# A depthwise convolution on TensorE: Toeplitz columns copied to be adjacent, a layer norm placed earlier, and loads in another order

### Which function is being tuned?

```python
n = rms_norm(x, norm1_g)
z = n @ w_in                                  # 1024 -> 6144: u, v, a, g, ga, gb
# A: spatial gating, a full 128x128 matrix over positions for each of 8 heads
v = layer_norm(gelu(z_v), sg_ln_g, sg_ln_b)
y_a = (gelu(z_u) * (W_s v + b_s)) @ w_a_out
# B: GLU, centred depthwise convolution over positions (31 taps, 1024 channels), LayerNorm, silu
h = z_a * sigmoid(z_g)
h = depthwise_conv(h, cv_dw_w, cv_dw_b)       # y[s, c] = sum_k h[s + k - 15, c] w[k, c] + b[c]
y_b = silu(layer_norm(h, cv_ln_g, cv_ln_b)) @ w_b_out
h = x + (sigmoid(z_ga) * y_a + sigmoid(z_gb) * y_b) @ w_o
# then h + w_down(gelu(dwconv3(n2 w_g)) * (n2 w_u)), and a final rms_norm
```

### Which lines change?

A block's taps are copied by ScalarE, in three parts, from `toe` into one buffer `toc`, where a channel's 96 columns are adjacent. The matmul reads 128 columns from there (the last 32 belong to the next channel or are zero; their results in PSUM rows 96 to 127 are not read). To make room `ut` has four buffers and no longer five, and `yo` is a ring of twelve half-tile pieces, stored in halves. The norm of the first three row groups of stage three runs in slots 3 to 9 of the last tile, with rows of its own in the small statistics tiles, and its silu in slots 10 to 12. At the start of stage three VectorE does the products ahead of the norm, and SyncE issues the convolution's rows of tile 1 ahead of x and w_o, and n and the rows of the fourth group ahead of w_a_out and w_b_out.

```diff
-        ut = [al("ut%d" % i, [128, T]) for i in range(5)]
+        ut = [al("ut%d" % i, [128, T]) for i in range(4)]
-        yo = [al("yo%d" % i, [128, 8, T], BF16) for i in range(2)]
+        yo = al("yo", [128, 12, T], BF16)
+        toc = al("toc", [128, 3 * (ST // 3) + 32 * ST], BF16)
...
+        PARTS = ((0, 10, 0), (10, 10, 10 * ST + 32), (20, 12, 20 * ST + 64))
+        toff = lambda c: c * ST + (0 if c < 10 else 32 if c < 20 else 64)
...
                 def conv(g):
                     b, c0, n = CG[g]
                     if c0 == 0:
-                        pe.wait_ge(*TOE[b % 2].upto(b))
+                        pe.wait_ge(*A.upto(("toc", b, 0)))
+                        if b == 0:
+                            pe.wait_ge(*V.upto("toc0"))
...
+                    if c0 in (10, 20):
+                        pe.wait_ge(*A.upto(("toc", b, c0 // 10)))
+                    h = hwin[b // 4 % 2]
...
-                        ins = pe.matmul(pb[0:ST, k * 86:(k + 1) * 86], lhsT=w[:, :, c0 + k], rhs=h[:, :, b % 4 * 32 + c0 + k], start=True, stop=True)
+                        ins = pe.matmul(pb[:, k * 86:(k + 1) * 86], lhsT=toc[:, toff(c0 + k):toff(c0 + k) + 128], rhs=h[:, :, b % 4 * 32 + c0 + k], start=True, stop=True)
...
+                def toe_cols(b, k):
+                    c0, n, off = PARTS[k]
+                    if k == 0:
+                        act.wait_ge(*TOE[b % 2].upto(b))
+                    if b:
+                        act.wait_ge(*P.upto(("conv", 7 * (b - 1) + (1, 3, 6)[k])))
+                    act.activation(out=toc[:, off:off + n * ST].rearrange("p (c m) -> p c m", c=n),
+                                   in_=toe[b % 2][:, :, c0:c0 + n].rearrange("p m c -> p c m"), func=AF.Copy).then_inc(*A.step(("toc", b, k)))
...
+                        if t == 0 and m > 12:
+                            toe_cols(0, m - 13)
+                        for g in CONV.get(16 * t + m, ()):
+                            if g % 7 in (1, 3, 6) and g // 7 + 1 < 32:
+                                toe_cols(g // 7 + 1, (1, 3, 6).index(g % 7))
+                        if t == N - 1 and m in (10, 11, 12):
+                            silu(0, m - 10)
...
+                dve.wait_ge(*P.upto(("g", N - 1, 1, 3)))
+                dve.wait_ge(*HGST[0].upto(N - 2))
+                dve.wait_ge(*HGST[1].upto(N - 1))
+                for (c0, n, off) in PARTS:
+                    dve.memset(toc[:, off + n * ST:off + n * ST + 32], 0.0).then_inc(*V.step("toc0"))
...
                         if t == N - 1:
-                            if m == 9:
+                            if m == 3:
                                 dve.wait_ge(*REP3.upto("all"))
                                 ln_a(0, 0)
-                            elif m in (11, 13):
-                                ln_b(0, (m - 11) // 2); ln_a(0, (m - 9) // 2)
-                            elif m == 15:
+                            elif m in (5, 7):
+                                ln_b(0, (m - 5) // 2); ln_a(0, (m - 3) // 2)
+                            elif m == 9:
                                 ln_b(0, 2)
...
                     for ob in range(8):
+                        prod_a(t, ob)
+                        if ob:
+                            prod_b(t, ob - 1)
                         if t + 1 < N:
                             if ob % 2 == 0:
                                 ln_a(t + 1, ob // 2)
                             else:
                                 ln_b(t + 1, ob // 2)
-                        prod_a(t, ob)
-                        if ob:
-                            prod_b(t, ob - 1)
...
                 def load_toe(b):
                     if b > 1:
+                        sp.wait_ge(*A.upto(("toc", b - 2, 2)))
                         sp.wait_ge(*V.upto(("conv", 7 * (b - 1) - 1)))
...
                 for i, (w, src, c0) in enumerate(((wGA, wb_g, 0), (wGB, wb_g, D), (wA, wb_a, 0), (wB, wb_b, 0))):
                     sp.dma_start(out=w[:], in_=wcols(src, 0, 8, c0, D)).then_inc(*W3[i].step("w", 16))
-                load_nt("s3", 0, ("u", N - 2, 7))
-                load_cr(0, 3)
+                    if i == 1:
+                        load_nt("s3", 0, ("u", N - 2, 7))
+                        load_cr(0, 3)
+                load_cr(1, 0); load_cr(1, 1)
                 load_nt("s3", 1, ("u", N - 1, 7))
...
                 load_cbo(0)
+                load_cr(1, 2)
                 for j in range(4):
                     load_x(0, j)
...
                 sp.dma_start(out=wO[:], in_=wcols(wb_o, 0, 8, 0, D)).then_inc(*W3[4].step("w", 16))
-                for j in range(3):
-                    load_cr(1, j)
```

More of the change, by code:

```diff
@@ L125, in build_nc @@
         mhalf = al("mhalf", [128, 4]); ss = al("ss", [128, 8]); ms = al("ms", [128, 8]); rstd = al("rstd", [128, 8])
-        bst = al("bst", [128, 4, 2, 6]); mv = al("mv", [128, 4, 2]); vr = al("vr", [128, 4]); vrs = al("vrs", [128, 4])
+        bst = al("bst", [128, 8, 2, 6]); mv = al("mv", [128, 8, 2]); vr = al("vr", [128, 8]); vrs = al("vrs", [128, 8])
         s13 = ExitStack()
@@ L250, in program @@
             ZERO, WPT = cnt("zero_stored"), cnt("taps_stored")
-            NTST, HGST, NTL, YST = pair("nt_stored"), pair("hg_stored"), pair("nt_landed"), pair("ya_stored")
+            NTST, HGST, NTL, YST = pair("nt_stored"), pair("hg_stored"), pair("nt_landed"), pair("ya_stored", 3)
             HW, TOE, CRST = pair("hwin_landed"), pair("toe_landed"), pair("conv_stored")
@@ L343, in conv @@
                     if c0 == 0:
-                        pe.wait_ge(*TOE[b % 2].upto(b))
+                        pe.wait_ge(*A.upto(("toc", b, 0)))
+                        if b == 0:
+                            pe.wait_ge(*V.upto("toc0"))
                         if b % 4 == 0:
                             pe.wait_ge(*HW[b // 4 % 2].upto(b // 4))
-                    h, w = hwin[b // 4 % 2], toe[b % 2]
+                    if c0 in (10, 20):
+                        pe.wait_ge(*A.upto(("toc", b, c0 // 10)))
+                    h = hwin[b // 4 % 2]
                     pb = bank(P8, ("conv", g))
                     for k in range(n):
-                        ins = pe.matmul(pb[0:ST, k * 86:(k + 1) * 86], lhsT=w[:, :, c0 + k], rhs=h[:, :, b % 4 * 32 + c0 + k], start=True, stop=True)
+                        ins = pe.matmul(pb[:, k * 86:(k + 1) * 86], lhsT=toc[:, toff(c0 + k):toff(c0 + k) + 128], rhs=h[:, :, b % 4 * 32 + c0 + k], start=True, stop=True)
                     ins.then_inc(*P.step(("conv", g)))
@@ L528, in silu @@
                         act.wait_ge(*CBT.upto(t - 1))
+                    if (t, j) == (0, 0):
+                        act.wait_ge(*V.upto(("vhat", N - 1, 3)))
                     act.wait_ge(*V.upto(("ln", t, j)))
                     act.activation(out=sr[:, j, :], in_=cr[(4 * t + j) % 3][:], func=AF.Silu).then_inc(*A.step(("sr", t, j)))
+                def toe_cols(b, k):
[6 more added lines that the diff above has]
+                                   in_=toe[b % 2][:, :, c0:c0 + n].rearrange("p m c -> p c m"), func=AF.Copy).then_inc(*A.step(("toc", b, k)))
                 act.wait_ge(*V.upto(("rows", N - 1, 2)))
@@ L545, in prog_act @@
                             n = 8 * t + hd
-                            if n > 4:
-                                act.wait_ge(*G.upto(("ya", (n - 5) // 8, (n - 5) % 8)))
+                            if n > 3:
+                                act.wait_ge(*G.upto(("ya", (n - 4) // 8, (n - 4) % 8)))
                             act.wait_ge(*P.upto(("u", t, hd)))
[L549 to L552, removed]
+                            act.activation(out=ut[n % 4][:], in_=P8.of(("u", t, hd))[:], func=AF.Gelu_apprx_tanh).then_inc(*A.step(("u", t, hd)))
+                        if t == 0 and m > 12:
[5 more added lines that the diff above has]
+                            silu(0, m - 10)
                 def gate(t, ob):
@@ L717, in ln_a @@
                     for half in range(2):
-                        dve.bn_stats(out=bst[:, j, half, :], in_=c[:, half * T:(half + 1) * T]).then_inc(*V.step(("bst3", t, j, half)))
+                        dve.bn_stats(out=bst[:, 4 + j, half, :], in_=c[:, half * T:(half + 1) * T]).then_inc(*V.step(("bst3", t, j, half)))
                     dve.wait_ge(*V.now())
-                    dve.bn_aggr(out=mv[:, j, :], in_=bst[:, j, :, :].rearrange("p a b -> p (a b)")).then_inc(*V.step(("mv3", t, j)))
+                    dve.bn_aggr(out=mv[:, 4 + j, :], in_=bst[:, 4 + j, :, :].rearrange("p a b -> p (a b)")).then_inc(*V.step(("mv3", t, j)))
                     dve.wait_ge(*V.now())
-                    dve.tensor_scalar(out=vr[:, j:j + 1], in0=mv[:, j, 1:2], scalar1=EPS, scalar2=None, op0=ALU.add).then_inc(*V.step(("vr3", t, j)))
-                    dve.scalar_tensor_tensor(out=c[:], in0=c[:], scalar=mv[:, j, 0:1], in1=lg_rep[:], op0=ALU.subtract, op1=ALU.mult).then_inc(*V.step(("lna", t, j)))
```

(23 more changed lines are left out.)

### Where does the old version spend its time?

How to read it: one execution, slowest core, us unless ns; L and a number is a source line. 1 busy time by engine, 2 the same in 40 slices (tenths; PEclk the granted TensorE clock), 3 DMA queues, 4 the chain that set the end, 5 groups by cost and what they waited for, 6 DMA issues and landing times.

```text
span 4193.6 us, 65087 instructions; the slowest of 8 cores (4173.0 to 4193.6 us)
## 1 busy us (share of the span) xinstructions
PE 4083.6 (97%) x22538; PEld 2246.1 (54%) x22538; DVE 2073.9 (49%) x3834; ACT 1478.3 (35%) x2369; POOL 775.3 (18%) x888
## 2 busy tenths in 40 slices
PE   6999999999979999999999999999999999999999
PEld 3444456666634444444444555555566665555555
DVE  2222245555554645455544555555555555555554
ACT  3444422222234444443433333333333333333333
POOL 1111122232333434343433000000000000000000
PEclk9999999999989999999999999999999999999999
DMA  8668566757496767777663811111101111111110
GB/s 189 161 164 172 143 162 187 206 179 217 153 249 145 192 153 191 156 185 154 179 164 112 237 51 51 51 52 41 40 28 46 52 51 51 51 51 51 51 37 30
DMA packets 488656, 507.14 MB, mean 121 GB/s; under 512 B 387154, under 2 KB 408658, under 8 KB 475824
## 3 DMA queue, kind: packets, MB, share of 16 engines
q1 hardware_dynamic: 438720, 331.71, 30.8%
q0 software_dynamic: 49616, 171.27, 14.8%
HBM read 336.25 MB, written 196.67 MB: 127 GB/s over the span
## 4 chain that ended last, share of the span: by engine, by line
PE 94%; DMA 2%; SPq 1%; DVE 1%; issue 1%; ACT 1%; POOL 0%; ACTq 0%; DVEq 0%; POOLq 0%
PE pb L273 65%; PE pb L455 14%; PE pb L274 9%; PE pb L350 4%; PE pb L287 1%; DMA toe<-wpt 0%; SPq L1057 0%; PE pb L338 0%; DMA VT<-norm_g 0%; ACT nT L486 0%; DMA cr<-crs 0%; SPq L1130 0%; DMA n2s<-n2r 0%; ACT sig L504 0%; DVE hgr L659 0%
## 5 line engine op out<-in xcount | busy, mean ns | idle before, releaser
L818 DVE SCALAR_TENSOR_TENSOR cc<-pb,FT,cc 128x257 f32<-128x257 f32 (+1 forms) x1408 | 583.6, 477 | 408.8 <-ACT cc L590 407.5
L273 PE MATMUL pb<-n2w,wgt 128*128 128x257 bf16 x4928 | 641.4, 274 | 2.6 <-DVE actf L840 2.6
L455 PE MATMUL pb<-wdn,actf 128*128 128x512 bf16 x2816 | 610.4, 379 | 0.0
L273 PE MATMUL pb<-n2w,wvl 128*128 128x512 bf16 x2464 | 593.9, 381 | 3.2 <-DVE cc L818 3.2
L273 PEld LDWEIGHTS pb<-n2w,wgt 128*128 128x128 bf16 x4928 | 482.8, 98 | 139.5 <-issue 3.4
L455 PEld LDWEIGHTS pb<-wdn,actf 128*128 128x128 bf16 x2816 | 275.7, 98 | 332.1
L885 POOL TENSOR_TENSOR rstd<-ms,mhalf 128x1 f32<-128x1 f32 (+1 forms) x144 | 88.4, 614 | 1739.9 <-DVE ms L878 1315.9
L588 ACT ACTIVATE cc<-pb,FT 128x256 f32<-128x256 f32 x352 | 198.4, 564 | 512.3 <-PE pb L274 512.3
L273 PEld LDWEIGHTS pb<-n2w,wvl 128*128 128x128 bf16 x2464 | 241.6, 98 | 223.3 <-issue 5.8
L873 DVE TENSOR_TENSOR hr<-pb,hr 128x512 f32<-128x512 f32 x128 | 88.5, 692 | 420.3 <-PE pb L455 420.3
L992 POOL TENSOR_TENSOR merged<-gA,gB 128x512 bf16<-128x512 f32 x128 | 203.3, 1588 | 389.3 <-DVE gB L777 389.1
(11 more groups left out here) (133 smaller groups left out, 5549.5 us busy)
## 6 DMA issues: line engine op xcount, KB each, us to landing
crs<-cout SPq DMA_DIRECT2D x16, 2064.0 KB, 14.2
nT<-nts SPq DMA_DIRECT2D x32, 1024.0 KB, 10.2
xr<-x SPq DMA_DIRECT2D x64, 512.0 KB, 6.5
hs<-xr POOLq DMA_DIRECT2D x64, 512.0 KB, 5.4
hr<-hs SPq DMA_DIRECT2D x64, 512.0 KB, 3.5
out<-hr POOLq DMA_DIRECT2D x64, 512.0 KB, 3.0
xb<-x SPq DMA_DIRECT2D x15, 2048.0 KB, 16.7
toe<-wpt SPq DMA_DIRECT2D x32, 768.0 KB, 7.4
```

The source lines that it names most:

```text
L273: pe.matmul(ps, lhsT=lhsT(kb), rhs=rhs(kb), start=(kb == 0), stop=False)
L455: ins = pe.matmul(pb[:], lhsT=actf[:, (NFB * t + fb) % NA, j * 128:(j + 1) * 128], rhs=wdn[fb // 8][:, fb % 8, half * T:(half + 1) * T], s ...
L818: dve.scalar_tensor_tensor(out=c[:, a:b], in0=ps[:, lo:lo + b - a], scalar=w, in1=c[:, a:b], op0=ALU.mult, op1=ALU.add).then_inc(*V.step(key))
```

### How long did it take before?

| What | Value |
|---|---|
| time, median of 3 runs | 4193.69 us |
| the profiled execution: time, span of its slowest core | 4194.68 us, 4193.6 us |
| busy share of the span: TensorE, VectorE, ScalarE, GpSimd | 97%, 49%, 35%, 18% |
| convolution matmuls, first and last start | 582.8 us, 1134.8 us |
| 600 to 800 us: busy TensorE, VectorE, ScalarE, GpSimd | 197.84, 110.21, 44.30, 63.19 us |
| 600 to 800 us: share of the DMA engines, rate | 0.61, 180 GB/s |
| load of a block's taps, issue to landing, min / median / max | 4.8 / 7.4 / 12.5 us |
| TensorE waits for taps, total and times | 5.0 us, 2 |
| 1200 to 1245 us: TensorE busy, granted clock, share of the DMA engines | 23.98 us, 0.78, 1.01 |

### What was predicted before the run?

The prediction took TensorE, busy nearly without a gap in the second of four stages, as the bound there. Its sum was 4193.7 - 103 (pace) - 18 (change to stage three) + 100 (stalls) = about 4173 us, range 4095 to 4245.

### What happened to the run time?

The edit cost 2.5% of the run time.

The changed kernel took 4305.26 us (median of 4, 4299.04 to 4307.62) against 4195.84 us before: a ratio of 1.0251, with a 95% interval of 1.0236 to 1.0266. It is slower by about 2.5%, 110 us; forecast were 4173 us, in a range that ended at 4245.

The account below looks back on a forecast made before the run.

Parts of the forecast that it names:

- The first step: Stage two: with adjacent weights the 1,024 convolution matmuls come near 0.057 us each, about 103 us off TensorE's path.
- The second step: Convolution, even blocks: ScalarE waits for taps and stalls TensorE, 4 us in ten blocks, 10 us in six, 100 us.
- The third step: Stage two: the 96 copies lie on ScalarE, 22% busy there, and cost no time by themselves.
- The fourth step: Change to stage three: rows issued earlier and the norm ahead take back some 18 us of TensorE's 9.24 and 11.74 us waits.
- the old waits for taps: Convolution: two waits for taps in the kernel before, 5 us, counted into the estimated stalls.
- The slower course: Convolution: strongest way to the slower side, stalls of 8 us in ten blocks and 18 us in six, 188 us, giving 4261 us.

### Why was the prediction wrong?

**The main cause of the measured outcome is the new wait of ScalarE for the taps.** The change puts a copy of each block's taps on ScalarE. The copy of a block's first part stands in ScalarE's program ahead of the next gelu, and asks for the taps after the second group of the block before, while their load still goes out only once the block before that one has been evicted. ScalarE waited 201.1 us in 29 of 32 blocks, and TensorE some 108 us behind it. With nothing changed but the taps' load, issued one block earlier, the 4305 us became 4182 us, ScalarE's wait 13.7 us, and TensorE's idle time over the convolution 1 us. The kernel then was 0.5% faster than before.

**The first step failed: the convolution's pace.** The prediction took 103 us off, since adjacent weights would bring these matmuls near the 0.057 us of the mixing matmuls. They came to 0.145 us from 0.158, worth 13 us for 1,024 of them (17 us by the means over the stage, 0.161 and 0.144 us). This is the largest error of the sum, some 86 to 90 us. The comparison was with matmuls that differ in two ways: their weights are adjacent, and so is their moving operand. The convolution's moving operand steps 128 elements from one column to the next, and the change left that as it was. In the kernel before, with operands taken from other places of the same buffers (so that the sums are others), the pace was 0.146 us with only the weights adjacent, 0.150 us with only the moving operand adjacent, and 0.041 us with both. The weight load's own time in the profile (257 ns down to 114) shows the cause that was removed and hides the one that stayed. On this the Trainium skill, in the page "SBUF — State Buffer", section "Door 1: The DMA port swizzle", says that accesses in one 16-byte line run at full bandwidth and each step to a new line pays. The measured paces agree with a penalty of that kind: every column of this operand lies in a line of its own.

**The second step was right in its mechanism and in the size of the waits, and lacked a term.** It put the stalls at 100 us: 4 us in ten even blocks, and 10 us in the six blocks behind a window load. The trace has seven of 2.3 to 4.2 us, mean 3.7, and six of 8.3 to 15.8 us, mean 12.8, all in even blocks. Against the kernel with the taps issued one block earlier the changed one spends 129.6 us more over the convolution: 107 us of waiting, and 22.6 us of longer matmuls. For those the sum had no term: behind the waits the granted clock was 0.50 in the stretch looked at, and the groups of eight matmuls that took longer than at full clock add up to 22.5 us. In the one wait that was followed row by row TensorE ran on for 8 us where 6 were assumed. That ScalarE is held in front of work that is ready agrees with the Trainium skill, "TensorE: Matmul & The Clock Gate", section "Architectural detail: the array is 16× 32×32, not 1× 128×128", which calls the queues of ScalarE and VectorE strictly first in, first out.

**The third step, that the copies cost nothing by themselves, held.** One copy takes 1.84 us, 186 us for all 96, and with the taps issued one block earlier TensorE was busy for 528.3 of 529.3 us beside them.

**The fourth step failed: 18 us were to come back at the change to stage three, and 5.2 us were lost.** TensorE's two waits there, 9.24 and 11.74 us, did go. But by the trace the norm and silu, now in the last tile, held up the mixing matmuls by 6.8 and 2.3 us, and SyncE spent 19.6 us on rows of tile 1 ahead of `ya` (the spatial branch's input of w_a_out), for which TensorE then waited 17.7 us. Moving those row loads behind `ya`, in the kernel with the taps issued one block earlier, made the stretch up to stage four 12.1 us shorter. A wait of 12.4 us for `ya` stayed; what holds it was not isolated.

**Sum.** Forecast were -103, +100 and -18 us. Measured were -13 to -17 us for the pace, about +130 us for the stalls with the lower clock, and -5 us for the old waits for taps that went; with small terms left open that makes +106 over the convolution, and +5 at the change of stage. The slower course that the prediction named, 4261 us, had stalls of 8 us in ten blocks and 18 us in six, 188 us together. It came nearer by luck: its stalls were too large, and it too was built on the pace of 0.057 us.

### What carries over to other kernels?

Before a pace is borrowed from another group of matmuls, both operands have to be compared: a strided moving operand hides the gain of a better weight layout, and here only the two together gave the factor of nearly four. A copy put into an in-order engine moves the deadline of its input forward; the load has to be issued as much earlier, or ready work behind the copy waits too. A load that is issued earlier in one queue makes all behind it later, so ask which of them TensorE needs first.

### What did the runs show of the hardware that was not expected?

- Strided operands do not add up: with 86 moving columns a matmul took 0.158 us with both operands strided, 0.150 or 0.146 us with one, 0.041 us with none. The adjacent weights had 128 columns and the strided ones 96, so what the number of columns does by itself is open.
- ScalarE's copy with strided reads was slow: 960 bf16 elements, each 64 bytes from the last, took 1.84 us, where a silu over 1,024 adjacent float32 elements took 1.06 us. Function and type differ too, so that the stride is the likely cause and not the proven one.
- The cost of a wait of 12 us did not end with it: seven matmuls of 512 columns took 2.96 us directly behind it at a granted clock of 0.50, where they take 1.53 us at full clock. Over the whole convolution this came to some 22.6 us.
- The strided convolution matmuls did not get slower with the clock: five of them took 0.72 us at a granted clock of 0.50 directly behind that wait, and 0.72 us at full clock (from 707.29 in the same trace). In these runs TensorE's clock did not set their pace of 0.145 us.
